# A hybrid decoder layer on eight cores: the S5 recurrence moved from a stage of its own into the slots of the SSD loop

**Trace summary.** How to read it: one execution, slowest core, us unless ns; L and a number is a source line. 1 busy time by engine, 2 the same in 40 slices (tenths; PEclk the granted TensorE clock), 3 DMA queues, 4 the chain that set the end, 5 groups by cost and what they waited for, 6 DMA issues and landing times.

```text
span 1939.8 us, 31616 instructions; the slowest of 8 cores (1921.4 to 1939.8 us)
## 1 busy us (share of the span) xinstructions
PE 1699.8 (88%) x10193; PEld 854.6 (44%) x10193; DVE 976.2 (50%) x1819; ACT 629.4 (32%) x1123; POOL 489.8 (25%) x542
## 2 busy tenths in 40 slices
PE   5999999999971446998997988968999999999997
PEld 1454564654540112443343443423444545656545
DVE  3543332345477971676766667672244433323345
ACT  4421111133440233664564654631221111111344
POOL 1110010067022653455464374440010100100000
PEclk9999999999985568998998998968999999999999
DMA  9714050022246236445335335366204230500012
GB/s 199 146 27 72 1 85 14 1 41 79 83 113 84 47 79 110 83 76 106 85 82 107 80 77 101 84 147 205 44 15 84 34 65 1 98 1 1 21 60 101
DMA packets 113259, 142.53 MB, mean 73 GB/s; under 512 B 18296, under 2 KB 87888, under 8 KB 111296
## 3 DMA queue, kind: packets, MB, share of 16 engines
q1 hardware_dynamic: 90384, 90.34, 19.0%
q0 software_dynamic: 22720, 50.18, 15.7%
HBM read 150.45 MB, written 38.93 MB: 98 GB/s over the span
## 4 chain that ended last, share of the span: by engine, by line
PE 73%; DVE 6%; DMA 6%; issue 4%; POOL 4%; SPq 3%; ACT 3%; DVEq 0%; POOLq 0%; ACTq 0%
PE ps L401 16%; PE ps L428 15%; PE ps L435 15%; PE ps L941 9%; PE ps L1309 6%; PE ps L954 3%; POOL arena L755 2%; PE ps L333 2%; DMA x<-xT 2%; DMA x<-ssd 1%; DMA arena<-vsc 1%; PE ps L1485 1%; SPq L1457 1%; PE ps L982 1%; ACT L1115 1%
## 5 line engine op out<-in xcount | busy, mean ns | idle before, releaser
L491 DVE TENSOR_TENSOR arena<-ps,arena 128x464 bf16<-128x464 f32 (+1 forms) x220 | 131.5, 598 | 464.0 <-PE ps L435 384.4
L428 PE MATMUL ps<-h,arena 128*128 128x464 bf16 (+1 forms) x1760 | 355.5, 344 | 8.2 <-DVE h L341 5.5
L435 PE MATMUL ps<-h,arena 128*128 128x464 bf16 (+1 forms) x1760 | 352.9, 344 | 0.0
L401 PE MATMUL ps<-arena 128*128 128x464 bf16 (+1 forms) x1760 | 325.6, 344 | 3.8 <-DVE arena L491 2.0
L459 ACT ACTIVATE arena<-ps 128x464 f32<-128x464 f32 (+1 forms) x220 | 114.8, 523 | 641.7 <-PE ps L428 628.7
L941 PE MATMUL ps<-h,arena 128*128 128x512 bf16 (+1 forms) x1280 | 263.3, 357 | 9.8 <-POOLq L293 9.3
L475 DVE SCALAR_TENSOR_TENSOR x<-ps,x 128x464 f32<-128x464 f32 (+1 forms) x320 | 190.8, 598 | 121.7 <-PE ps L401 114.8
L428 PEld LDWEIGHTS ps<-h,arena 128*128 128x128 bf16 x1760 | 172.7, 98 | 156.8 <-issue 15.2
L401 PEld LDWEIGHTS ps<-arena 128*128 128x128 bf16 x1760 | 172.0, 98 | 150.1 <-issue 7.5
L435 PEld LDWEIGHTS ps<-h,arena 128*128 128x128 bf16 x1760 | 172.9, 98 | 143.4 <-issue 1.6
L941 PEld LDWEIGHTS ps<-h,arena 128*128 128x128 bf16 x1280 | 109.5, 103 | 127.8 <-issue 32.6
(11 more groups left out here) (259 smaller groups left out, 1944.0 us busy)
## 6 DMA issues: line engine op xcount, KB each, us to landing
x<-esc SPq DMA_DIRECT2D x32, 384.0 KB, 5.4
x<-ssd SPq DMA_DIRECT2D x64, 192.0 KB, 3.4
ssds<-x SPq DMA_DIRECT2D x64, 192.0 KB, 2.1
arena<-ffn_wg POOLq DMA_DIRECT2D x22, 512.0 KB, 12.1
arena<-ffn_wu POOLq DMA_DIRECT2D x22, 512.0 KB, 14.3
arena<-ffn_wd POOLq DMA_DIRECT2D x22, 512.0 KB, 23.0
arena<-w_ssd POOLq DMA_DIRECT2D x8, 1024.0 KB, 14.6
x<-x_scr SPq DMA_DIRECT2D x8, 1024.0 KB, 18.1
```

What stands on the lines that cost most here:

```text
L401: mm = pe.matmul(po[:, :w], wd_s(b, fc)[:, dc * 128:(dc + 1) * 128], actb[T % 2][:, fc, :w], start=(fc == 0), stop=(fc == G - 1))
L428: mm = pe.matmul(pg[:, :w], wg_s(b, fc)[:, kc * 128:(kc + 1) * 128], h[:, kc, t0:t0 + w], start=(kc == 0), stop=(kc == 7))
L435: mm = pe.matmul(pu[:, :w], wu_s(b, fc)[:, kc * 128:(kc + 1) * 128], h[:, kc, t0:t0 + w], start=(kc == 0), stop=(kc == 7))
L491: dve.tensor_tensor(out=actb[T % 2][:, fc, :w], in0=ps[2 + n % 2][:, :w], in1=sg[n % 2][:, :w], op=ALU.mult).then_inc(sem("prod"), 1)
```

**Old kernel.**

- three runs: 1937.4, 1942.26, 2151.49 us; median 1942.26 us
- the profiled execution: 1940.86 us, span of its slowest core 1939.8 us
- PE busy over the span: 1699.8 us (88%)
- DVE / ACT / POOL busy: 976.2 (50%) / 629.4 (32%) / 489.8 us (25%)
- PEclk, 40 slices: 9999999999985568998998998968999999999997

**Reference program.**

```python
x += 0.5 * swiglu(rms(x), ffn1)                       # d_model 1024, d_ff 2816
p = rms(x) @ w_in                                     # [S5 u 512 | SSD z 1536 | xBC 2560 | dt 24]
# S5: 32 groups of 16 channels, each drives a 64-dim complex diagonal state
s_t = abar * s_{t-1} + bbar @ u_t;  y5 = Re(C s) + D u
v = gelu(y5);  o5 = v * sigmoid(v @ w_glu + b_glu)
# SSD (Mamba-2): causal conv of width 4, 24 heads x 64, 4 B/C groups, state 128, chunks of 128
xs, B, C = silu(conv(xBC));  y = ssd_chunked(xs, softplus(dt), a, B, C) + D xs
o_ssd = grouped_rmsnorm(y * silu(z))                  # 4 groups of 384
x += concat(o5, o_ssd) @ w_out                        # 2048 -> 1024
x += 0.5 * swiglu(rms(x), ffn2);  return rms(x), final S5, SSD and conv states
```

**Change tried.** The stage of the S5 recurrence, the GLU stage and the barrier are gone. Iteration i enters the SSD loop at slot 3 + 7i/2 (rounded down) as job `sbu` (its input matmuls) and leaves three or four slots later as two jobs `sy` (its output matmuls). VectorE's scans and its back-turning products stand at the front of the slots between, ahead of the evacuation of that slot's transposes. The 20 GLU tiles are jobs of slots 66 to 69. The phase tables are made by GpSimd during the first FFN, written to DRAM, and come back 256 KB at a time into one buffer; inputs and matrices are streamed too. The finished SSD output of groups 0 to 2 is written to DRAM and loaded again at slot 62. Transposes and small tables of the u stage are put between its projections; the SSD constants and the first diagonal matrices are loaded and built there. Cut to its core:

```diff
+    def s5_in(i):
+        return 3 + 7 * i // 2
+
+    def s5_out(i):
+        return s5_in(i) + (3 if i % 2 else 4)
...
+        for i_ in range(16):
+            if K_ == s5_out(i_):
+                add_jobs((K_, 3), ("sy", 0, 0, i_), ("sy", 0, 1, i_))
+            if K_ == s5_in(i_):
+                add_jobs((K_, 3), ("sbu", 0, 0, i_))
+        if K_ >= 66 and K_ < 70:
+            n0_, n1_ = ((0, 4), (4, 8), (8, 14), (14, 20))[K_ - 66]
+            add_jobs((K_, 3), *[("glu", 0, n_ // 4, n_ % 4) for n_ in range(n0_, n1_)])
...
+    def load_u_sp(i):
+        if i >= 2:
+            sp.wait_ge(sem("v_out"), 32 * (i - 1))
+            wait_full(sp, "sy", 0, 1, i - 2)
+        for q in range(2):
+            g = 2 * i + q
+            sp.dma_start(out=U[i % 2][:, q, :], in_=u_scr[16 * g:16 * g + 16].rearrange("c j b -> j c b")).then_inc(sem("ul%d" % (i % 2)), 16)
+        sp.dma_start(out=Bq[i % 2], in_=b_scr[:, i]).then_inc(sem("bl%d" % (i % 2)), 16)
+
+    def load_e_sp(i):
+        if i:
+            sp.wait_ge(sem("rem"), i)
+        sp.dma_start(out=E, in_=e_scr[:, i]).then_inc(sem("el"), 16)
+
+    def store_v_sp(i):
+        sp.wait_ge(sem("gelu"), i + 1)
+        for q in range(2):
+            sp.dma_start(out=v_scr[:, 2 * i + q], in_=U[i % 2][:, q, 0:272]).then_inc(sem("v_out"), 16)
+
+    def store_om_sp(g, tt):
+        sp.wait_ge(sem("scl"), 5 * g + tt)
+        sp.dma_start(out=om_scr[:, tt - 1, 3 * g:3 * g + 3, :], in_=oms[tt - 1]).then_inc(sem("omst"), 16)
+
+    def s5_slot_sp(K):
+        for i in range(16):
+            if K == s5_out(i) + 2:
+                store_v_sp(i)
+        for i in range(1, 16):
+            if K == s5_in(i) - 1 and i >= 2:
+                load_u_sp(i)
+            if K == s5_in(i):
+                load_e_sp(i)
+        if K == 61:
+            sp.wait_ge(sem("fin"), 16)
+            sp.wait_ge(sem("hist"), 16)
+            sp.dma_start(out=s5p_d, in_=plast).then_inc(sem("st_s5"), 16)
+            for c in range(2):
+                sp.dma_start(out=s5s_d[:, c], in_=fin[c]).then_inc(sem("st_s5"), 16)
+        if K == 62:
+            sp.wait_ge(sem("st_s5"), 48)
+            sp.wait_ge(sem("v_out"), 512)
+            sp.wait_ge(sem("omst"), 192)
+            for t in range(4):
+                sp.dma_start(out=om[t][:, 0:9, :], in_=om_scr[:, t]).then_inc(sem("omin%d" % t), 16)
+        if K == 64:
+            wait_full(sp, "z", 3, 4, 2)
+            for kt in range(4):
+                sp.dma_start(out=vch[:, kt], in_=v_scr[:, 8 * kt:8 * kt + 8, :, 0:256].rearrange("j g c b -> (g c) j b")).then_inc(sem("v_in"), 16)
+                sp.dma_start(out=vsm[:, kt], in_=v_scr[0:4, 8 * kt:8 * kt + 8, :, 256:272].rearrange("j g c b -> (g c) j b")).then_inc(sem("v_in"), 16)
...
+    def s5_slot_pool(K):
+        for i in range(16):
+            if K == s5_in(i) + 1:
+                wait_evac(pool, "sbu", 0, 0, i)
+                pool.tensor_tensor(out=T1[:, 0], in0=T1[:, 0], in1=T2[:, 1], op=ALU.add)
+                pool.tensor_tensor(out=T1[:, 1], in0=T1[:, 1], in1=T2[:, 0], op=ALU.subtract).then_inc(sem("wv"), 1)
+            if K == s5_in(i) + 3:
+                pool.wait_ge(sem("rem"), i + 1)
+                if i:
+                    wait_full(pool, "sy", 0, 1, i - 1)
+                pool.tensor_tensor(out=plast[:, 0, i:i + 1], in0=T1[:, 0, 255:256], in1=T3[:, 1, 255:256], op=ALU.subtract)
+                pool.tensor_tensor(out=plast[:, 1, i:i + 1], in0=T1[:, 1, 255:256], in1=T3[:, 0, 255:256], op=ALU.add)
+                pool.tensor_tensor(out=hist[:, 0, 1:256], in0=T1[:, 0, 0:255], in1=T3[:, 1, 0:255], op=ALU.subtract)
+                pool.tensor_tensor(out=hist[:, 1, 1:256], in0=T1[:, 1, 0:255], in1=T3[:, 0, 0:255], op=ALU.add).then_inc(sem("hist"), 1)
...
+        elif kind == "sbu":
+            pe.wait_ge(sem("ul%d" % (m % 2)), 32 * (m // 2 + 1))
+            pe.wait_ge(sem("bl%d" % (m % 2)), 16 * (m // 2 + 1))
+            for c in range(2):
+                for q in range(2):
+                    mm = pe.matmul(bank[64 * q:64 * q + 64, 256 * c:256 * c + 256], Bq[m % 2][:, c, 64 * q:64 * q + 64], U[m % 2][:, q, 0:256], start=True, stop=True)
+        elif kind == "sy":
+            q, gg = tt, 2 * m + tt
+            if m == 0 and q == 0:
+                pe.wait_ge(sem("tz"), 128)
+            pe.matmul(bank[:, 0:272], Tz[:, gg, :], U[m % 2][:, q, 0:272], start=True, stop=False)
+            if q == 0:
+                pe.wait_ge(sem("hist"), m + 1)
+                pe.wait_ge(sem("hs0"), m + 1)
+            for c in range(2):
+                mm = pe.matmul(bank[:, 0:272], Cblk[64 * q:64 * q + 64, m, c, :], hist[64 * q:64 * q + 64, c, :], start=False, stop=(c == 1))
+            if q == 0:
+                for c in range(2):
+                    for r in range(2):
+                        mm = pe.matmul(bank[64 * r:64 * r + 64, 272 + 16 * c:288 + 16 * c], Bq[m % 2][:, c, 64 * r:64 * r + 64], U[m % 2][:, r, 272:288], start=True, stop=True)
+        elif kind == "glu":
+            if tt == 0 and m == 0:
+                pe.wait_ge(sem("w_glu"), 16)
+                pe.wait_ge(sem("v_in"), 128)
+            n = 512 if tt < 4 else 64
+            for k4 in range(4):
+                rhs = vch[:, k4, :, 64 * tt:64 * tt + 64] if tt < 4 else vsm[:, k4]
+                mm = pe.matmul(bank[:, :n], wglu[:, k4, m * 128:(m + 1) * 128], rhs, start=(k4 == 0), stop=(k4 == 3))
...
-                    act.wait_ge(sem("d_one"), 2)
+                    act.wait_ge(sem("tabs"), 1)
+                    act.wait_ge(sem("kst"), 128)
...
+    def s5_job_dve(i, kind, g, q, m):
+        dve.wait_ge(sem("a_full"), i + 1)
+        bank = ps[i % 3]
+        if kind == "sbu":
+            dve.wait_ge(sem("el"), 16 * (m + 1))
+            dve.wait_ge(sem("fpre"), 2)
+            if m:
+                dve.wait_ge(sem("hist"), m)
+            X = bank.rearrange("p (c b) -> p c b", c=2)
+            dve.tensor_tensor(out=T1, in0=X, in1=E[:, 0, None, :].to_broadcast([128, 2, 256]), op=ALU.mult)
+            dve.tensor_tensor(out=T2, in0=X, in1=E[:, 1, None, :].to_broadcast([128, 2, 256]), op=ALU.mult).then_inc(sem("a_dve"), 1)
+            return
+        if q == 0:
+            dve.tensor_tensor(out=fin[0][:, m, :], in0=fin[0][:, m, :], in1=bank[:, 272:288], op=ALU.add)
+            dve.tensor_tensor(out=fin[1][:, m, :], in0=fin[1][:, m, :], in1=bank[:, 288:304], op=ALU.add).then_inc(sem("fin"), 1)
+            if m:
+                dve.wait_ge(sem("gelu"), m)
+        dve.scalar_tensor_tensor(out=Yb[:, q, :], in0=U[m % 2][:, q, 0:272], scalar=s5v[:, 2 * m + q:2 * m + q + 1], in1=bank[:, 0:272],
+                                 op0=ALU.mult, op1=ALU.add).then_inc(sem("a_dve"), 1)
+
+    def s5_scan_dve(K):
+        for i in range(16):
+            if K == s5_in(i) + 1:
+                dve.wait_ge(sem("wv"), i + 1)
+                rbc = mag8[:, i:i + 1].to_broadcast([128, 256])
+                dve.tensor_tensor_scan(out=T2[:, 0, :], data0=rbc, data1=T1[:, 0, :], initial=0.0, op0=ALU.mult, op1=ALU.add)
+                dve.tensor_tensor_scan(out=T2[:, 1, :], data0=rbc, data1=T1[:, 1, :], initial=0.0, op0=ALU.mult, op1=ALU.add).then_inc(sem("scan"), 1)
+            if K == s5_in(i) + 2:
+                dve.wait_ge(sem("scan"), i + 1)
+                dve.tensor_tensor(out=T1, in0=T2, in1=E[:, 0, None, :].to_broadcast([128, 2, 256]), op=ALU.mult)
+                dve.tensor_tensor(out=T3, in0=T2, in1=E[:, 1, None, :].to_broadcast([128, 2, 256]), op=ALU.mult).then_inc(sem("rem"), 1)
+
+    def glu_dve(i, k, mo):
+        n, w = 4 * k + mo, 512 if k < 4 else 64
+        wait_evac(dve, "glu", 0, k, mo)
+        if k < 4:
+            out = o5[:, mo, 512 * k:512 * k + 512].rearrange("p (b j) -> p b j", j=8)
+            in0, sgv = vch[:, mo, :, 64 * k:64 * k + 64], sgl[n % 2].rearrange("p (j b) -> p b j", j=8)
+        else:
+            out = o5[:, mo, TP:NT].rearrange("p (b j) -> p b j", j=4)
+            in0, sgv = vsm[:, mo], sgl[n % 2][:, :w].rearrange("p (j b) -> p b j", j=4)
+        dve.tensor_tensor(out=out, in0=in0.rearrange("p j b -> p b j"), in1=sgv, op=ALU.mult).then_inc(sem("o5"), 1)
...
+        dve.wait_ge(sem("xspill"), 144)
         for K in range(NK_ + 4):
             g, s = gs(K)
+            s5_scan_dve(K - 1)
             if K < NK_:
                 tev_dve(K)
                 m_dve(K)
                 ce_dve(K)
...
+    def ec_pool():
+        pool.wait_ge(sem("pow"), 1)
+        for q in range(4):
+            if q:
+                pool.wait_ge(sem("es"), 32 * q)
+            pool.tensor_copy(out=Ec4[:, :, 0], in_=cn8[:, 4 * q:4 * q + 4])
+            step_pool(pool.tensor_copy(out=Es4[:, :, 0], in_=sn8[:, 4 * q:4 * q + 4]))
+            for k in range(8):
+                w = 1 << k
+                for a, e in ((0, min(w, 64)), (64, 128))[:1 + w // 128]:
+                    sh = [128, 4, e - a]
```

(112 more changed lines are left out.)

521 lines of the change are left out of this document (200 added, 321 removed).

**Forecast.** It took a chain across engines with TensorE idle to bound the kernel before the SSD loop, and TensorE as fuller engine inside; 1942 - 173 + 35 + 25 + 20 = 1849 us, predicted 1845 us, 1800 to 1892 in 8 of 10 cases.

**After the run.** Slower: a run takes 2.0% more time than it did.

| | before | after |
|---|---|---|
| measured, median | 1939.83 us (4 runs, from 1937.24) | 1979.18 us (4 runs, from 1977.63) |
| ratio of the two | | 1.0205, 95% interval 1.0179 to 1.023 |
| span of the profiled core | 1939.8 us | 1978.4 us |
| first copy of transposes (slot 0 of the SSD loop) | 766.6 us | 640.0 us |
| slots 0 to 2 | 26.6 us | 22.1 us |

A slot is taken here from VectorE's copy of its transposes (line 1174 before, 1325 after) to the next such copy. The loop starts 126.6 us earlier, slots 3 to 59 take 139.6 us more, and the last slots and the drain (slot 67 to the output projection) 32.4 us more; with -4.5 and -2.2 us for the rest that is +38.7 us.

The account below looks back on a forecast made before the run.

Parts of the forecast that it names:

- The sum of the forecast: Whole kernel: 1942 us, less 173 for the earlier loop start, plus 35, 25 and 20 us, gives 1849 us.
- the fuller engine: SSD loop: TensorE, 87 of 100 us busy against VectorE's 67, so nearly all its added 35 us must show.
- the fixed order of the engines: SSD loop slots: scans and products push back the transposes' evacuation, turning some hidden time into waits, 25 us added.
- The first term: SSD loop: TensorE receives roughly 35 us of added work at full clock, nearly all of it showing.
- hide in the gaps: SSD loop: VectorE's added 110 to 115 us fit its gaps, a third of some 510 us.
- 173 us earlier: Start of the SSD loop: 213 us leave the path, first projections' evacuation near 604 us, so about 173 us earlier.
- 604 us: Start of the SSD loop: when ScalarE may evacuate the first projections, after u, matrices and small tables are written.
- 20 us for the reload of 4.7 MB and the GLU's drain: Loop's end: slot 62's reload queues ahead of state loads, plus the GLU's drain, 20 us more.
- The other side: SSD loop: nothing hides, 223 us show, 1992 us; slower by over 2% had chance 0.02.
- the tail: End of the loop: 20 us, counted among the 223 us that show if nothing hides.

**Why the prediction was wrong.**

The forecast was 1845 us, in a range of 1800 to 1892 us. The kernel took 1979.18 us against 1939.83 us before. A slowdown of over 2% had been given a chance of 2%; the measured ratio is 1.0205, with an interval of 1.0179 to 1.023. The sum of the forecast missed by 130 us: 80 us in slots 3 to 59, 46 us at the start of the loop and 12 us at its end, less some 8 us elsewhere.

**The main cause.** The S5 recurrence costs more inside the SSD loop's slots than it did alone. Alone, its iterations followed each other every 5.35 us, as GpSimd's combining in the chain of waits of the kernel before shows:

```profile
634.99 0.91 POOL x L1766
...
640.34 0.91 POOL x L1766
...
645.69 0.91 POOL x L1766
```

Inside, 16 iterations lengthened slots 3 to 59 from 453.2 to 592.8 us, 8.7 us for each. That 139.6 us and 32.4 us at the loop's end outweigh the 126.6 us by which the loop starts earlier. That this stretch decides is shown: with all S5 operations in it cut to 16 columns, the gelu made a copy, the S5 jobs off the three PSUM job banks and three weight loads moved, it took 485.2 us, 107.6 of the 139.6 us less, and the kernel took 1874.31 us, 0.9697 of the time of the kernel before beside it.

**What bounds the slots: the failed step.** The sum took TensorE as the fuller engine (87 of 100 us busy), let only its added work show, 35 us, and added 25 us for the fixed order of the engines: 60 us for slots 3 to 59. Measured were 139.6 us. In TensorE's time the terms came out so:

| slots 3 to 59 | forecast | measured |
|---|---|---|
| new S5 matmuls | 35 us | 32.7 us |
| the projection and convolution matmuls that were there before | nothing | 33 us more |
| idle time of TensorE | 25 us more | 75 us more |

The first term was right. The step that failed is that the work of VectorE, ScalarE and GpSimd would hide in the gaps. A slot is a chain through TensorE, ScalarE, VectorE and GpSimd in fixed order, and the engines' idle time in it was not slack that other work could fill: TensorE's idle time went from 52 to 127 us, and its clock fell with it. The sum also had no term for the gelu's table loads, for the job banks or for loads that come late.

With all S5 operations in the slots cut to 16 columns and the gelu a copy the stretch fell to 524.3 us, so 68.5 us hang on the columns and the gelu. The other 71.1 us stayed, with VectorE's S5 operations still at 49 of 106 us and GpSimd's at 28 of 57 us. Of the 71.1 us, 39.1 us went when the S5 jobs were also taken off the three PSUM job banks and three weight loads were moved (485.2 us). In the last 32.0 us TensorE is busy 21 us longer than before, 19.7 us of that with the short S5 matmuls, and idle 11 us longer. The stores of finished SSD output, which the change also put into these slots, stayed in every kernel; their part is not shown.

**The parts, each taken away alone** from the changed kernel, as the change of slots 3 to 59 in one execution each: the gelu made a copy, which removes 33 table loads of 1.28 us, 22.6 us; S5 jobs off the job banks, 21.6 us; scans and back products cut to 16 of 256 columns, which takes 34 us from VectorE, 19.2 us; weight loads moved away from the small S5 loads, 16.4 us; the streamed loads cut to an eighth and less, 2.3 us. For the scans and for the weight loads that execution was 5 and 3 us faster than the kernel's median, for the gelu 3 us slower, so these parts are uncertain by as much. No single part is the cause; together they are about 82 of 139.6 us.

**The clock.** The forecast charged the existing matmuls nothing. TensorE's granted clock fell from 0.95 to 0.87 over these slots, and the projection and convolution matmuls, the same in number, took 33 us longer there and 35 us over the kernel. This goes with the idle time and is inside the 139.6 us: the kernel with S5 emptied, off the job banks and with the weight loads moved had TensorE idle 64 us and the clock at 0.94. The clock has two levels, 1.2 and 2.4 GHz, and a value between them is a mean over time. The Trainium skill, "TensorE: Matmul & The Clock Gate", Part 1: The HAM clock gate, says that the default state is throttled and activity releases the throttle; the trace agrees, with a granted clock of 0.50 in the S5 stage before, where TensorE was busy 19.89 of 40 us, and 0.95 in slots 3 to 59 before, where it was busy 400.69 of 453 us.

**The start of the loop.** Forecast: 173 us earlier. Measured: 126.6 us. The forecast took the projections at 776.8 us in the chain for the first ones. The view of that line shows the first at 741.2 us, hidden in the wait for constants, and the first slot's copy of transposes stood at 766.6 us:

```profile
L941 PEld LDWEIGHTS ps<-h,arena x1280: 95/98/152, 741.2 to 1272.9; 128*128 128x128 bf16 x183
```

After the change the first projections stand open, since ScalarE may empty them only after the small tables' store has landed, at 619.4 us (forecast: 604 us), and the first copy follows at 640.0 us. The chain shows what ended last, not what was done first.

**The end of the loop.** Forecast: 20 us for the reload of 4.7 MB and the GLU's drain. Measured: 32.4 us, and without the reload 30.2 us remain (64.4 against 34.2 us before). So the reload is worth about 2 us, and that the size was near is partly luck. The loads that gather the GLU's input stand in the chain there; whether they or the GLU's jobs cost the 30.2 us is not shown.

**The other side.** The forecast also said how the kernel could become slower: if all added work of VectorE, GpSimd and TensorE and the tail showed in the slots, 223 us, the time would be 1992 us. That is near the 1979 us, and its chance was set far too low. But it is near by luck too: it kept the start 173 us earlier, where 126.6 us were measured, and its 223 us stand against 172.0 us in the slots and at the end (139.6 + 32.4), of which a part came through banks, late loads, table loads and a lower clock, which it does not name.

**What to carry to other kernels.**

Idle time of engines in a tightly chained loop is not room for more work. Before moving a stage into it, compare what an iteration costs alone (here 5.35 us, four engines overlapped) with what it adds to the chain, and charge every engine's part, a table switch and each buffer that the new jobs hold, not only the fullest engine's. Look also at which large transfers run in the same slots as the new small ones: it was their neighbour, not their size, that made the loads of matrices late. And when an operation is cut down to see what it costs, read from the trace how much of its time went: here 16 of 256 columns still left VectorE's S5 operations 49 of 106 us.

**What the runs showed of the hardware.**

- Small loads waited for large ones issued beside them. A 64 KB load of matrices, issued at 968.73 us for the iteration of slot 34, took 16.98 us, against a median of 2.6 us over all 16. A 2 MB weight load had been issued from GpSimd's queue just ahead of it:

```profile
967.31 1.16 POOL L762 DMA_DIRECT2D arena<-w_ssd  x2
```

Cutting these loads to an eighth left TensorE's waits for them as they were (24.5 and 24.0 us). Moving the weight loads ended them and cut VectorE's waits for tables from 23.9 to 15.1 us.
- VectorE's products of two on-chip f32 operands took 0.68 us in the median and up to 4.15 us. The timeline in slot 22 shows two of the long ones:

```profile
859.01 2.75 POOL L1015 TENSOR_TENSOR arena<-arena 128x1536 bf16<-128x1536 bf16 x1 [5.44 <-DVE arena L1387]
...
859.44 2.87 DVE L1442 TENSOR_TENSOR arena<-arena 128x512 f32<-128x512 f32 x1
...
861.71 1.28 POOL L962 TENSOR_TENSOR x<-x 128x384 f32<-128x384 f32 x1
862.23 1.31 DVE L1443 TENSOR_TENSOR arena<-arena 128x512 f32<-128x512 f32 x1
```

A GpSimd pass began ahead of each of these two, and the product ended only after it. The Trainium skill, "SBUF — State Buffer", section "SBUF: two separate sides", states that a VectorE operation with two SBUF inputs and a GpSimd operation that reads SBUF share a port pair: the one that starts first holds it for its whole instruction and the other blocks; these rows agree (2.87 us beside the 2.75 us pass). The 32 products took 36.6 us where 0.68 us each would be 21.8 us.
- An activation table switch cost 1.28 us, and the activation followed at once (load at 1025.03 us, gelu at 1026.32 us). Around a gelu between silus that is 2.57 us for 0.66 us of work.
